# Four modulation slices of the first mixer summed on GpSimd, and its first projection chunk taken pass by pass

**Profile.** One profiled execution on the slowest core, in us unless ns is written; L12 is line 12 of the kernel. 1 busy time (PEld: TensorE's weight loads), 2 busy tenths in 40 slices (PEclk: granted clock), 3 DMA queues, 4 the chain that ended last, 5 costly groups with the idle time before them and its releaser, 6 DMA issues.

```text
span 1211.5 us, 19089 instructions
## 1 busy us (share of the span) xinstructions
PE 1163.9 (96%) x7498; PEld 1006.6 (83%) x7498; DVE 718.8 (59%) x1042; ACT 564.3 (47%) x767; POOL 53.9 (4%) x61
## 2 busy tenths in 40 slices
PE   4899998899999989999999999999999999999997
PEld 1487785599999988647999999999999988999996
DVE  1578336465555476755465456666677776654653
ACT  3863242443434362644243246666666665433432
POOL 2000042000000070000000000000000000000000
PEclk9999999999999999999999999999999999999998
DMA  9685372998655460617645634555555434745500
GB/s 330 213 284 172 112 272 53 299 271 261 202 169 163 154 159 1 229 51 252 211 168 200 226 105 118 143 157 156 156 156 144 139 132 161 272 177 208 184 24 35
DMA packets 201057, 209.61 MB, mean 173 GB/s; under 512 B 5819, under 2 KB 166854, under 8 KB 200806
## 3 DMA queue, kind: packets, MB, share of 16 engines
q1 hardware_dynamic: 197536, 201.47, 52.5%
q0 software_dynamic: 1648, 5.03, 1.6%
q10 hardware_dynamic: 1814, 2.30, 0.6%
HBM read 207.72 MB, written 2.01 MB: 173 GB/s over the span
## 4 chain that ended last, share of the span: by engine, by line
PE 89%; DVE 3%; DMA 3%; ACT 2%; SPq 2%; issue 1%; ACTq 0%; DVEq 0%
PE bank L1998 22%; PE bank L2000 22%; PE bank L1999 22%; PE bank L1844 3%; PE bank L1845 3%; PE bank L1846 3%; PE bank L2270 2%; DMA weight_pool<-in_mod_w_dram 2%; SPq L471 2%; PE bank L1795 1%; PE bank L2397 1%; DMA normed<-in_ctx_dram 1%; PE bank L2382 1%; PE bank L2373 1%; PE bank L2407 1%; PE bank L2253 1%
## 5 line engine op out<-in xcount | busy, mean ns | idle before, releaser
L1998 PE MATMUL bank<-hT_high,mlp_up_high 128*128 128x256 f32 x512 | 145.2, 284 | 0.9 <-DVE hT_low L1441 0.9
L1999 PE MATMUL bank<-hT_low,mlp_up_high 128*128 128x256 f32 x512 | 144.9, 283 | 0.0
L2000 PE MATMUL bank<-hT_high,mlp_up_low 128*128 128x256 f32 x512 | 144.9, 283 | 0.0
L1998 PE MATMUL bank<-od_w_high,hT_high 128*128 128x384 f32 x376 | 130.1, 346 | 0.0
L2000 PE MATMUL bank<-od_w_high,hT_low 128*128 128x384 f32 x376 | 126.1, 335 | 0.0
L1999 PE MATMUL bank<-od_w_low,hT_high 128*128 128x384 f32 x376 | 125.8, 335 | 0.0
L1124 DVE TENSOR_TENSOR mlp_down_low<-weight_pool,mlp_down_high 128x2048 fp32r<-128x2048 f32 x32 | 73.3, 2289 | 59.2 <-ACT mlp_down_high L652 59.2
L1124 DVE TENSOR_TENSOR od_w_low<-weight_pool,od_w_high 128x3072 fp32r<-128x3072 f32 x24 | 80.5, 3356 | 41.1 <-ACT od_w_high L652 41.1
L1998 PEld LDWEIGHTS bank<-hT_high,mlp_up_high 128*128 128x128 f32 x512 | 98.1, 192 | 2.8 <-issue 1.9
L1998 PE MATMUL bank<-mlp_down_high,hidden_high 128*128 128x512 f32 x256 | 99.9, 390 | 0.0
L1999 PE MATMUL bank<-mlp_down_low,hidden_high 128*128 128x512 f32 x256 | 99.9, 390 | 0.0
(11 more groups left out here) (350 smaller groups left out, 2636.4 us busy)
## 6 DMA issues: line engine op xcount, KB each, us to landing
weight_pool<-in_mlp_w_dram SPq DMA_DIRECT2D x64, 1024.0 KB, 7.6
weight_pool<-in_od_w_in_dram SPq DMA_DIRECT2D x72, 512.0 KB, 5.3
weight_pool<-in_mod_w_dram SPq DMA_DIRECT2D x22, 1024.0 KB, 11.2
weight_pool<-in_ffn_w_in_dram SPq DMA_DIRECT2D x44, 512.0 KB, 5.6
weight_pool<-in_gla_w_in_dram SPq DMA_DIRECT2D x12, 1024.0 KB, 6.0
weight_pool<-in_ffn_w_out_dram SPq DMA_DIRECT2D x22, 512.0 KB, 7.0
weight_pool<-in_gla_w_out_dram SPq DMA_DIRECT2D x2, 2048.0 KB, 14.2
weight_pool<-in_ev_w_in_dram SPq DMA_DIRECT2D x4, 1024.0 KB, 6.5
```

What stands on the lines that cost most here:

```text
L1998: mm(out_, left[0], right[0], start=start, stop=False, **flag)
L1999: mm(out_, left[0], right[1], start=False, stop=False, **flag)
L2000: return mm(out_, left[1], right[0], start=False, stop=stop, **flag)
```

**Timings so far.**

| what | value |
|---|---|
| median of 3 runs | 1213.39 us (1212.96 to 1214.83) |
| profiled execution | 1213.36 us, span 1211.5 us, granted clock 0.996 |
| busy: PE, DVE, ACT, POOL | 1163.9, 718.8, 564.3, 53.9 us |
| gate input matmuls (L1840) | 43.41 to 51.2 us, in two groups of four |
| first matmul of chunk k0 (L1844) | 50.64 us |
| PE busy between 50 and 160 us | 100% of every 10 us |
| DVE busy between 70 and 110 us | 9.96, 7.62, 9.90 and 10.00 of each 10 us |
| POOL work between 44 and 160 us | one memset of 1.8 us |

**Computes.**

```python
silu_c = jax.nn.silu(c); silu_cc = jax.nn.silu(c_ctx)
mod_l = (silu_c @ mod_w[i] + mod_b[i]).reshape(bsz, N_MOD, 1, D_MODEL)
mod_c = (silu_cc @ mod_w[i] + mod_b[i]).reshape(N_MOD, 1, D_MODEL)
h_lat = modulate(rms_norm(lat, norm_g[i, 0]), mod_l[:, 0], mod_l[:, 1])
h_ctx = modulate(rms_norm(cx, norm_g[i, 0]), mod_c[0], mod_c[1])
# gla_mixer: z = h @ w_in, for context and latent tokens (512 in all)
q, k, v, r, glr = jnp.split(z, ...)                 # 512, 512, 1024, 1024, 32 columns
glr = glr.reshape(bsz, length, 2, GLA_RANK)
g = jax.nn.log_sigmoid(jnp.einsum('blzr,zrk->blzk', glr, w_gate) + b_gate) / GLA_GATE_NORM
...
lat = lat + mod_l[:, 2] * rms_norm(y_lat, norm_g[i, 1])
h = modulate(rms_norm(lat, norm_g[i, 2]), mod_l[:, 3], mod_l[:, 4])
lat = lat + mod_l[:, 5] * rms_norm(swiglu(h, ...), norm_g[i, 3])
```

**Change tried.** Slices 4 to 7 leave TensorE, ACT and DVE but for a last step. GpSimd multiplies each of the eight weight tiles by its column of the vector and adds it to a running sum (15 instructions on 128x512 a slice); TensorE adds the partitions with four matmuls of one column; DVE adds the bias. Ring slots of these slices are freed by GpSimd. In the first chunk the passes are taken one after the other: high weights and high tokens, then high weights and low tokens, then low weights. The gate inputs are made in between, four matmuls on 32 rows each, from partial sums that one more matmul adds. GpSimd makes the high part of chunk k0. Abs moves from ACT to DVE, and ACT and DVE take some of their work in another order.

```diff
+            def mod_sums(i):                              # GpSimd
+                for k in range(KD):
+                    e = L["mod", i, k // 4]
+                    if k % 4 == 0:
+                        g.wait_ge(e.sem, e.value)
+                    w = pv(e)[:, k % 4, :]
+                    done = 15 * (i - 4) + 2 * k
+                    if k == 0:
+                        g.tensor_scalar(slice_sums(i), w, silc[:, k, 0:1], None, ALU.mult).then_inc(s["mod_sums"], 1)
+                    else:
+                        g.tensor_scalar(w, w, silc[:, k, 0:1], None, ALU.mult).then_inc(s["mod_sums"], 1)
+                        g.wait_ge(s["mod_sums"], done)
+                        g.tensor_tensor(slice_sums(i), slice_sums(i), w, ALU.add).then_inc(s["mod_sums"], 1)
...
+            first = L[GLA_CHUNKS[0]]
+            g.wait_ge(first.sem, first.value)
+            g.wait_ge(s["hT_dve"], 6)
+            for half in range(2):
+                at = SLOT // 2 * half
+                g.tensor_copy(gla_high[0][:, at:at + SLOT // 2], pool[:, first.at + at:first.at + at + SLOT // 2]).then_inc(s["gla_hi_first"], 1)
...
+            mod_sums(4)
+            mod_sums(5)
+            mod_sums(6)
             g.wait_ge(s["ke_ready"], 2)
             g.wait_ge(s["kd_ready"], 4)
             g.memset(work[:, 12288:14336], 0.0).then_inc(s["pool_zeroed"], 1)
+            mod_sums(7)
...
@@ ring slots of the slices @@
-                ring_chunk(("mod", i, half), (4, 512), mod_v[:, 4 * half:4 * half + 4, i, :], ("mod_rows", i + 1))
+                ring_chunk(("mod", i, half), (4, 512), mod_v[:, 4 * half:4 * half + 4, i, :],
+                           ("mod_rows", i + 1) if i < 4 else ("mod_sums", 15 * (i - 4) + 8 * half + 7))
@@ ACT @@
-            gla_split_high(0)
-            for zh in range(8):
-                z, h = zh // GH, zh % GH
-                act.wait_ge(s["gate_ps"], zh + 1)
-                act.activation(G1[:, z, h, :], bank[zh % 4][:, :], ACT.Identity, bias=...)
             gla_split_high(1)
-            for z in range(2):
-                chain(act.activation(G2[:, z], G1[:, z], ACT.Abs))
-            for z in range(2):
-                chain(act.activation(G2[:, z], G2[:, z], ACT.Exp, scale=-1.0))
+            gate_inputs(0)
+            gate_exp(0)
+            gate_inputs(1)
+            gla_split_high(2)
+            gate_exp(1)
             for z in range(2):
                 act.activation(G2[:, z], G2[:, z], ACT.Ln, bias=1.0).then_inc(s["gate_ln"], 1)
-            gla_split_high(2)
-            mod_copy(4)
@@ DVE @@
+            def gate_abs(z):
+                dve.wait_ge(s["gate_in"], GH * (z + 1))
+                dve.scalar_tensor_tensor(out=G2[:, z], in0=G1[:, z], scalar=-1.0, in1=G1[:, z], op0=ALU.mult, op1=ALU.max).then_inc(s["gate_abs"], 1)
             gla_split_low(0)
+            gate_abs(0)
...
             gla_split_low(1)
+            gate_abs(1)
             proj(0)
             proj(1)
+            gla_split_low(2)
             gate_logs(0)
+            proj(2)
             gate_scan(0)
             gate_ends(0)
-            gla_split_low(2)
-            for j in range(2, 4):
-                proj(j)
+            proj(3)
             gla_split_low(3)
             gate_to_ends(0)
-            mod_reduce(4)
+            mod_column(4)
@@ PE @@
+            def mod_column(i):
+                pe.wait_ge(s["mod_sums"], 15 * (i - 4) + 15)
+                pe.wait_ge(s["mod_cols"], i - 1)
+                pe.wait_ge(s["gate_in"], 2 * GH)
+                for c in range(4):
+                    ins = mm(slice_bank(i, 1)[:, c:c + 1], slice_sums(i)[:, P * c:P * c + P], stat[:, 176:177], start=True, stop=True)
+                ins.then_inc(s["mod_turned"], 1)
...
-            for zh in range(8):
-                if zh >= 4:
-                    pe.wait_ge(s["gate_in"], zh - 3)
-                mm(bank[zh % 4][:, :], wgate[:, P * zh:P * zh + P], glrT, start=True, stop=True).then_inc(s["gate_ps"], 1)
+            def gate_row():
+                mm(bank[1][:, :], spread, glr_parts, start=True, stop=True).then_inc(s["glr_ps"], 1)
+            def gate_products(z):
+                if z:
+                    pe.wait_ge(s["gate_in"], GH)
+                for h in range(GH):
+                    lo = 2 * RANK * h
+                    mm(bank[h][:, :], wgate[lo:lo + 2 * RANK, P * z:P * z + P], glrT[lo:lo + 2 * RANK, :], start=True, stop=True)\
+                        .then_inc(s["gate_ps"], 1)
...
+            def gla_first_chunk():
+                for part in range(2):
+                    for k in range(KD):
+                        if k % 4 == 0:
+                            pe.wait_ge(s["gla_hi_first"], k // 4 + 1)
+                            pe.wait_ge(s["gla_hT_lo" if part else "gla_hT_hi"], k // 4 + 1)
+                        if part == 0 and k == 4:
+                            gate_row()
+                        for half in range(2):
+                            mm(bank[4 + half][:, :], w[0][:, k, P * half:P * half + P], gla_tokens[part][:, k, :], start=(part + k == 0), stop=False)
+                    gate_products(part)
+                pe.wait_ge(s["gla_lo"], 1)
+                for half in range(2):
+                    for k in range(KD):
+                        ins = mm(bank[4 + half][:, :], w[1][:, k, P * half:P * half + P], gla_tokens[0][:, k, :], start=False, stop=(k == KD - 1))
+                    ins.then_inc(s["proj_ps"], 1)
...
             for c in range(len(GLA_CHUNKS)):
-                gla_chunk(c)
+                if c:
+                    gla_chunk(c)
+                else:
+                    gla_first_chunk()
                 for i in turn_next:
-                    mod_turn(i)
+                    mod_column(i)
                 turn_next = LATE_AFTER.get(c, ())
-                for i in turn_next:
-                    if i == 4:
-                        pe.wait_ge(s["gate_in"], 8)
-                    mod_slice(i)
```

More of the change, by code:

```diff
@@ L180, in program @@
         kd = view(work, 10240, 2, GH, SEQ)
-        wgate = work[:, 10240:10240 + 2 * GLA_QK]
-        glrT = work[:, 10240 + 2 * GLA_QK:10240 + 2 * GLA_QK + 512]
+        wgate = work[:, 10240:10240 + 2 * P]
+        glrT = work[:, 10496:11008]
+        glr_parts = work[:, 11008:11520]
+        spread = work[:, 11520:11648]
         kT = view(work, 12288, GH, 512)
@@ L201, in slice_rows, with slice_sums, slice_count @@
             at = 512 * (i % 2)
-            return work[:, 4096 + at:4608 + at] if i < 4 else xn[:, 0, at:at + 512] if i < 8 else hTs[:, at:at + 512]
+            return work[:, 4096 + at:4608 + at] if i < 4 else hTs[:, at:at + 512]
+        def slice_sums(i):
+            return normed[:, 512 * (i - 4):512 * (i - 4) + 512]
+        def slice_count(i):
+            return i + 1 if i < 4 else i - 3
         def slice_bank(i, turned):
@@ L274, in program @@
         names = """c_loaded vecs_loaded consts_loaded x_loaded ctx_loaded small_loaded gain_loaded gate_w_loaded table_copied bias_loaded stored
-            pool_zeroed silc_zeroed dve_init vec_ps vec_cols silu_done mod_rows mod_loaded mod_copied mod_turned mod_cols eff_ready
+            pool_zeroed silc_zeroed dve_init vec_ps vec_cols silu_done mod_sums mod_rows mod_loaded mod_copied mod_turned mod_cols eff_ready
             std_ready mean_ready root_ready row_ps row_out ev_hi ev_lo xn_ready xT_ps hT_act hT_dve
-            glr_ps glr_ready gate_ps gate_in gate_ln gate_sum exp_b decay_ready d_ready exp_d kd_ready ke_ready
+            gla_hi_first glr_ps glr_ready gate_ps gate_in gate_abs gate_ln gate_sum exp_b decay_ready d_ready exp_d kd_ready ke_ready
             gla_hT_hi gla_hT_lo gla_hi gla_lo half_used proj_ps proj_out silu_r gr_ready keT_ps keT_act keT_dve sT_ps sT_ready upd_ps state_ready inter_ps o_ps o_sq o_sum o_std og_ready
@@ L366, in program @@
                 L["mod", i, half] = plan(f"mod{i}_{half}", 4096 * (i - 8) + 2048 * half,
-                                         [(0, (4, 512), mod_v[:, 4 * half:4 * half + 4, i, :])], ("mod_rows", i + 1),
+                                         [(0, (4, 512), mod_v[:, 4 * half:4 * half + 4, i, :])], ("mod_rows", slice_count(i)),
                                          ring=f"w_ring{2 * (i - 8) + half}")
@@ L378, in program @@
                     L["mod", 11, half] = plan(f"mod11_{half}", 8192 + 2048 * half,
-                                              [(0, (4, 512), mod_v[:, 4 * half:4 * half + 4, 11, :])], ("mod_rows", 12),
+                                              [(0, (4, 512), mod_v[:, 4 * half:4 * half + 4, 11, :])], ("mod_rows", slice_count(11)),
                                               ring=f"w_ring{(4, 0)[half]}")
@@ L489, in _ @@
                 fetch(L[key])
+                if key == ("mod", 3, 1):
+                    sp.dma_start(wglr[:, :, :], gin[:, :, 3072:3104]).then_inc(s["small_loaded"], 16)
                 if key == ("v", 0, 1):
@@ L526, in _ @@
```

(132 more changed lines are left out.)

**Effect.** Run time went up by 3.3%.

The kernel after takes 1254.27 us against 1213.46 us before, measured on the same chip: ratio 1.0334, 95% interval 1.0322 to 1.0347. It is slower where faster was forecast, and lies far outside the range of 1204 to 1217 us.

The account below looks back on a forecast made before the run. TensorE was taken as the bound, VectorE close behind. Of the savings on slices and gates, 3.5 us behind v0 and perhaps 1 us would stay, 4 to 5 us less: 1209 us, between 1204 and 1217.

Parts of the forecast that it names:

- GpSimd keeps pace with 16 to 20 us a slice: GpSimd's sums for slices 4 to 7: 16 to 20 us each, slice 5 done at 80 to 86 us, TensorE hardly delayed.
- If VectorE's traffic stretches a slice to 24 us: Slower case: slice 5 done at 95 us, TensorE waits 10 us ahead of q1, about 1219 us; slower had chance 0.20.
- The gate matmuls on 32 rows and the pass-wise first chunk: First chunk on TensorE: gate matmuls cost about 4.5 us less; k0 ends at about 57 us instead of 62.
- TensorE reaches v0, the first v chunk, hardly earlier: Ahead of v0: VectorE has its low part at 89 to 90 us, so TensorE loses nearly all of its first 8 us.
- Some 7 us less for the slices on TensorE: Slices 4 to 7: products 7.7 and transposes 2.4 us go, about 3 us return; 3.5 us saved each side of v0.
- 4 to 5 us of all this arriving: Net gain at the kernel's end: 3.5 us saved behind v0 plus perhaps 1 us of the early lead.
- the 1 us expected to be left at v0: At v0: perhaps 1 us of TensorE's first 8 us gain stays after its wait for VectorE.

**Why the prediction was wrong.**

The main cause of the loss is GpSimd's pace beside a busy VectorE: slices 4 to 6 of the modulation took it 34 to 39 us each. TensorE stood 41.1 us at the partition sums of slices 4, 5 and 7, and the kernel lost 40.8 us. With the same instructions over 8 of 512 columns it took 1211.00 us instead of 1254.27; with the slices back on TensorE and the rest of the change kept, 1212.37 us.

- **GpSimd keeps pace with 16 to 20 us a slice, so slice 5 is done at 80 to 86 us and TensorE hardly notices.** This is the step that failed. Slice 5 was done at 110.5 us, and TensorE stood 25.4 us for it. Two terms were wrong. The multiply was put at 0.6 to 1 us from a memset's rate; it takes 1.56 us, so that a slice takes 22 us even undisturbed (8 multiplies, 7 adds of 1.28 us, short gaps). That alone would end slice 5 near 85 us from the actual start of 40.75 us, an estimate. The larger term was left out of the sum: beside a VectorE instruction on SBUF operands GpSimd stands still for most of the time. A multiply took 5.78 us beside two of them, a split of a weight chunk and the Abs of the gates. Such waits make the other 12 to 17 us of each of the slices 4 to 6. Cutting VectorE's gate work, with GpSimd's instructions untouched, brought slice 5 from 34.4 to 27.7 us and slice 6 from 38.6 to 26.1 us.
- **If VectorE's traffic stretches a slice to 24 us, TensorE waits 10 us and the kernel takes 1219 us.** The right mechanism was named as the way to the other side, but with 24 us a slice, and one chance in five for any slowdown. For such slices the price was fair: with GpSimd summing only half of the columns, slices 4 and 5 took 23.3 and 29.1 us and the kernel 1223.48 us. The profile before had what was needed to expect more: VectorE was busy for 7.6 to 10 of each 10 us between 70 and 110 us, where slice 5 was to be summed. The price also left out the ring: a late slice holds up the loads behind it. With TensorE's partition sums moved behind the last chunk, so that it waited for none of them in between, the kernel still took 1243.74 us, with TensorE idle for 17.75 us ahead of a chunk whose load stood in the queue behind slice 6.
- **The gate matmuls on 32 rows and the pass-wise first chunk end that chunk, k0, at 57 us instead of 62.** The step held: k0 ended at 54.3 us, and the gate matmuls took 1.14 us for four instead of 3.70 us. That it came out better than said is luck: ScalarE began to scale the tokens 2.8 us earlier than before, ahead of all this, where the forecast priced nothing. Two further edits, of a small load and of the sharing of the tokens, lie there and were not tested alone. Without the 2.8 us k0 would end near 57 us, an estimate.
- **TensorE reaches v0, the first v chunk, hardly earlier, since VectorE has the logarithm at 72 us, the scan at 80 and the low part of q1, the chunk ahead of v0, at 84 us.** This held. With nearly no sums on GpSimd (8 of 512 columns) the logarithm was done at 72.7 us, the scan at 79.5 and q1's split at 82.6. TensorE waited 6.08 us for that split and reached v0 at 90.4 us, where it was 89.4 before. Not foreseen was that the idle time costs again: in that stretch the granted clock was 0.66, that is, part of it at 1.2 GHz, where it had been 1.00 (2.4 GHz).
- **Some 7 us less for the slices on TensorE, 4 to 5 us of all this arriving.** A slice's products and transposes took 1.92 and 0.60 us, its partition sum takes 0.95 us at full clock, as estimated at 0.9. Four sums at 0.9 us are 3.6 us, so the forecast's own terms give 6.5 us rather than 7. Behind v0 the gain came as forecast, 3.3 us against 3.5. But the 1 us expected to be left at v0 was a loss of 1 us, so that the net without GpSimd's delay was 2.4 us, about half of the forecast: the early gain went to VectorE and to the slower clock.

**What to carry to other kernels.**

Work moved to GpSimd beside a busy VectorE gets little more than what is left of the time. Take its free time and add the time of VectorE's instructions on SBUF operands that fall into it, as an upper bound, and ask whether the reader can wait that long. For slices 4 to 6 such instructions covered 18, 19 and 27 us, and GpSimd lost 13, 12 and 17. Take the duration of the very operation; here a multiply by a column cost 1.56 us where 0.6 to 1 us had been guessed from a memset. And where the work holds a slot of a ring, its delay also reaches loads that have nothing to do with it; relieving an engine that is followed closely by another (here TensorE by VectorE) returned 2.4 us even without GpSimd's delay.

**What the runs showed of the hardware.**

- A GpSimd instruction that meets a running VectorE instruction with two SBUF operands waits for nearly all of it, whatever its own size: 0.20 us became 2.35 us with 8 columns, 1.56 us became 5.78 us with 512 columns beside two such instructions. A one-input TENSOR_SCALAR of 128x2048 (1.22 us) held it up as well. Copies out of PSUM and a memset did not disturb it (an add of 1.28 to 1.29 us beside either).
- The order of arrival decides who pays. Of a GpSimd add and a VectorE split of 128x2048, the add took 3.30 us and the split 2.29 when the split was 0.12 us ahead, and 1.28 and 3.41 us when the add was 0.02 us ahead. A multiply that was ahead delayed the split far less: with the partition sums moved to the end, one of 1.56 us that had begun 0.35 us before a split kept its time, and the split took 2.48 us. Why the two differ is open.
- A GpSimd multiply of 128x512 float32 by a column takes 1.56 us, an add of two such tiles 1.26 to 1.30 us when nothing disturbs it. VectorE adds or subtracts 128x2048 in 2.29 us, 0.57 us per 512 columns. By "GPSIMD Engine Reference" of the Trainium skill, at its opening, VectorE is roughly twice as fast for elementwise arithmetic; for the add the trace agrees, with 2.2 times. For work with one tensor input the distance is larger here: VectorE's TENSOR_SCALAR of 128x2048 (a minimum with a constant) took 1.23 us, 0.31 us per 512 columns, against 1.56 us for GpSimd's multiply.
- During TensorE's wait for slice 5 the granted clock was 0.50 (1.2 GHz), and over the 10 us in which q1 then ran it averaged 0.58: most of its matmuls of 256 columns followed each other at 0.21 us, where they did at 0.12 us before. Each wait thus costs more than its length, though here TensorE's shorter work about made up for it.
